# Twelve weight blocks multiplied as 512-column products, V and v blocks taken by twos, the first gain applied behind x^T

### Which function is being tuned?

```python
def first_block(x, ...):
    x = x + 0.5 * swiglu(rms_norm(x, ffn1_norm[l]), ffn1_wg[l], ffn1_wu[l], ffn1_wd[l])      # width 2816
    x = x + hybrid_mixer(rms_norm(x, mix_norm[l]), ...)   # q, k, v, u_f and two gates from one w_in;
                                     # Fourier branch and differential attention, 4 heads; merged @ w_out
    x = x + 0.5 * swiglu(rms_norm(x, ffn2_norm[l]), ffn2_wg[l], ffn2_wu[l], ffn2_wd[l])
    return rms_norm(x, final_norm)

def gmlp_mixer(h, w_in, ln_g, ln_b, w_s, b_s, w_out):
    u, v, z = jnp.split(h @ w_in, 3, axis=-1)             # 2048 wide each
    v = layer_norm(jax.nn.gelu(v), ln_g, ln_b)
    mixed = einsum(w_s masked, v by groups of 128 tokens) + b_s
    y = jax.nn.gelu(u) * mixed * jax.nn.silu(z)
    return y @ w_out

def second_block(x, ...):
    x = x + gmlp_mixer(rms_norm_2(x, a_norm_g[0]), ...)
    k, v = jnp.split(rms_norm_2(x, g_kv) @ w_kv, 2, axis=-1)
    x = x + chunk_attention_mixer(rms_norm_2(x, b_norm_g[0]), k, v, b_w_qz, b_rel_bias, b_w_out)  # 16 heads
    return rms_norm_2(x, final_norm_g)
```

### What was edited?

`wide_to_features` takes a source for x^T, and is used for 12 more blocks: q, k and uf of the mixer's first half; z and u of the gated MLP's first two slices; k, q and z of the chunked attention's first slice, k and q of its second. Their right halves are copied by ScalarE and their left halves added by VectorE, into the tiles that the plain copies filled (q with its scale in both steps); silu and gelu of the four MLP blocks then read SBUF instead of PSUM. In the V product of the gated MLP, two blocks are multiplied together for token tile 1; the chunked attention's v blocks 2 and 3 stand next to each other and are multiplied as a pair for both tiles, with one more SBUF tile. At the start the gain of the first norm is not broadcast to 128 partitions by a 0.5 MB load: 8 rows of 128 are loaded, transposed, and multiplied in where VectorE copies x^T out of PSUM; the second half row of tile 0 is squared by VectorE; all four x^T banks go through `XTF`. `bias_prepare` comes after the lo parts of the first pass.

The diff, cut to its core:

```diff
-BLOCKS += [("chunk", k, i) for k, i in (("v", 0), ("v", 1), ("k", 0), ("q", 0), ("z", 0), ("k", 1), ("q", 1), ("v", 2),
-                                        ("z", 1), ("bout", 0), ("k", 2), ("q", 2), ("z", 2), ("k", 3), ("v", 3), ("q", 3),
+BLOCKS += [("chunk", k, i) for k, i in (("v", 0), ("v", 1), ("k", 0), ("q", 0), ("z", 0), ("k", 1), ("q", 1), ("v", 2), ("v", 3),
+                                        ("z", 1), ("bout", 0), ("k", 2), ("q", 2), ("z", 2), ("k", 3), ("q", 3),
                                         ("z", 3), ("bout", 1), ("bout", 2), ("bout", 3))]
...
-PAIR0 = {"mixin": 1, "ffn2": 2, "vgate": 3, "chunk": 7}
-
-WIDE = [("ffn2", "gate", 1)] + [("ffn2", k, i) for i in range(2, NF) for k in ("gate", "up")]
-WIDE += [("gmlp", k, i) for i in range(2, 7) for k in ("z", "u")] + [("gmlp", "z", 7)]
+PAIR0 = {"mixin": 1, "ffn2": 2, "vgate": 3, "chunk": 7, "chunk2": 8}
+
+WIDE = [("mixin", k, 0) for k in ("q", "k", "uf")] + [("ffn2", "gate", 1)] + [("ffn2", k, i) for i in range(2, NF) for k in ("gate", "up")]
+WIDE += [("gmlp", k, i) for i in range(0, 7) for k in ("z", "u")] + [("gmlp", "z", 7)]
+WIDE += [("chunk", "k", 0), ("chunk", "q", 0), ("chunk", "z", 0), ("chunk", "k", 1), ("chunk", "q", 1)]
...
+        def load_gain_first(engine):
+
+            engine.dma_start(G8, T[GAINS[0]][0].rearrange("(k p) -> k p", p=P)).then_inc(S["gain0"], 16)
...
-        def wide_to_features(pe, b, banks, free):
+        def wide_to_features(pe, b, banks, free, x=None):
             n = NTH[b]
             wh, wl = v3(HI[n % NHL][:, :], KD), v3(LO[n % NHL][:, :], KD)
-            x4 = XT_ALL[:, :].rearrange("p (c k t) -> p c k t", c=2, k=KD)
+            x4 = (x or XT_ALL)[:, :].rearrange("p (c k t) -> p c k t", c=2, k=KD)
             for f, bank in enumerate(banks):
...
             busy(pe, 13)
+            pe.wait_ge(S["gain0"], 16)
+            pe.transpose(ACC[1][:, 0:KD], G8, IDENT[0:KD, 0:KD]).then_inc(S["gc_ps"], 1)
             transposes(pe, 0, 0)
...
         def m_scores(pe, j):
-            pe.wait_ge(S["m_q"], j + 1)
-            pe.wait_ge(S["m_k"], j + 1)
+            if j:
+                pe.wait_ge(S["m_q"], j)
+                pe.wait_ge(S["m_k"], j)
+            else:
+                pe.wait_ge(*summed(("mixin", "q", 0), 1))
+                pe.wait_ge(*summed(("mixin", "k", 0), 1))
...
+            pe.wait_ge(S["lo"], n + 3)
+            wide_to_features(pe, ("mixin", "q", 0), (G, ACC[0]), ((S["xt_lo"], 8), (S["xt_lo"], 8)))
+            pe.wait_ge(S["lo"], n + 4)
+            wide_to_features(pe, ("mixin", "k", 0), (U, ACC[2]), ((S["xt_lo"], 8), (S["res"], 4)))
+            pe.wait_ge(S["lo"], n + 5)
+            wide_to_features(pe, ("mixin", "uf", 0), (R, M), ((S["xt_lo"], 8), (S["m_v"], 1)))
+            m_scores(pe, 0)
...
-            one_to_tokens(pe, n + 2, ACC[3], 0, 1).then_inc(S["used"], 1)
             pe.wait_ge(S["lo"], n + 4)
             one_to_tokens(pe, n + 3, ACC[1], 1, 0).then_inc(S["pair0"], 1)
-            one_to_tokens(pe, n + 3, ACC[3], 1, 1).then_inc(S["used"], 1)
+            pair_to_tokens(pe, n + 2, ACC[3], XT, 1).then_inc(S["used"], 2)
...
             for i in range(2):
-                n = NTH["gmlp", "z", i]
-                pe.wait_ge(S["lo"], n + 1)
-                pe.wait_ge(S["silu"], H0["gmlp"] + i)
-                to_features(pe, n, G, XT).then_inc(S["used"], 1)
+                z, u = ("gmlp", "z", i), ("gmlp", "u", i)
+                pe.wait_ge(S["lo"], NTH[z] + 1)
+                wide_to_features(pe, z, (G, R), [summed(("gmlp", "z", 0), f) if i else (S["xt_lo"], 16) for f in range(2)])
                 if i == 1:
                     mix(0, M)
-                pe.wait_ge(S["lo"], n + 2)
-                pe.wait_ge(S["act_b"], ACT_B0["gmlp"] + i)
-                to_features(pe, n + 1, U, XT).then_inc(S["used"], 1)
+                pe.wait_ge(S["lo"], NTH[u] + 1)
+                wide_to_features(pe, u, UB[i], (summed(("gmlp", "u", 0), 0) if i else (S["xt_lo"], 16), (S["a_v"], 5 + i)))
             mix(1, M)
-            contract(pe, "gmlp", 0)
+            contract_ready(pe, "gmlp", 0)
+            contract_part(pe, "gmlp", 0, 0)
+            pe.wait_ge(*summed(("gmlp", "u", 1), 1))
+            contract_part(pe, "gmlp", 0, 1).then_inc(S["used"], 1)
...
-            pe.wait_ge(S["b_k"], i + 1)
-            pe.wait_ge(S["b_q"], i + 1)
+            if i < 2:
+                pe.wait_ge(*summed(("chunk", "k", i), 1))
+                pe.wait_ge(*summed(("chunk", "q", i), 1))
+            else:
...
-            project("k", 0, G, XK)
-            pe.wait_ge(S["xt_lo"], 24)
-            project("q", 0, U, XT)
-            pe.wait_ge(S["b_v"], 1)
-            project("z", 0, M, XT)
+            def wide(b, banks, free, x=None):
+                pe.wait_ge(S["lo"], NTH[b] + 1)
+                wide_to_features(pe, b, banks, free, x)
+
+            wide(("chunk", "k", 0), WK[0], [(S["xt_lo"], 16 + 4)] * 2, XK_ALL)
+            wide(("chunk", "q", 0), WQ[0], [(S["xt_lo"], 24)] * 2)
+            wide(("chunk", "z", 0), WZ, ((S["b_v"], 1), (S["xt_lo"], 24)))
             b_scores(pe, 0)
-
-            project("k", 1, ACC[0], XK)
-            project("q", 1, ACC[1], XT)
+            wide(("chunk", "k", 1), WK[1], ((S["b_v"], 2), summed(("chunk", "q", 0), 0)), XK_ALL)
+            wide(("chunk", "q", 1), WQ[1], (summed(("chunk", "q", 0), 1), summed(("chunk", "z", 0), 1)))
             b_pT(pe, 0)
-            pe.wait_ge(S["b_sz"], 1)
-            project("v", 2, M, XK)
+            pe.wait_ge(S["lo"], n + 9)
+            pair_to_tokens(pe, n + 7, M, XK, 0).then_inc(S["pair0"], 1)
+            pe.wait_ge(*summed(("chunk", "k", 1), 0))
+            pair_to_tokens(pe, n + 7, ACC[1], XK, 1).then_inc(S["used"], 2)
...
-            pe.wait_ge(S["b_sz"], 3)
-            project("v", 3, M, XK)
             b_pT(pe, 2)
             pe.wait_ge(S["b_pTa"], 4 + 1)
             project("q", 3, U, XT)
-            pe.wait_ge(S["b_v"], 4)
+            pe.wait_ge(S["b_sz"], 3)
             b_pv(pe, 2)
             b_scores(pe, 3)
...
+        def rows_first(dve, t):
+            c = RS_COL["norm", 0, t][0]
+            dve.wait_ge(S["rsqrt"], RS_ORDER.index(("norm", 0, t)) + 1)
+            for n in range(2):
+                dve.tensor_scalar(XN[:, half_row(t, n)], X[:, half_row(t, n)], ST[:, c:c + 1], None,
+                                  ALU.mult).then_inc(S["xn"], 1)
+
+        def xf(b):
+            return v3(XTF[:, b * 512:(b + 1) * 512], 4)
+
+        def xt_first(dve, b):
+            dve.wait_ge(S["xt_ps"], b + 1)
+            dve.tensor_tensor(xf(b), v3(XBANK[b][:, :], 4), fbc(GC[:, 4 * (b % 2):4 * (b % 2) + 4], P),
+                              ALU.mult).then_inc(S[f"xf{b}"], 1)
...
         def xt_hi_first(act, b):
             act.wait_ge(S[f"xf{b}"], 1)
-            act.activation(xt_dst(XT[0], b), v3(XTF[:, b * 512:(b + 1) * 512], 4), ACT.Copy).then_inc(S["xt_hi"], 1)
+            act.activation(xt_dst(XT[0], b), xf(b), ACT.Copy).then_inc(S["xt_hi"], 1)
...
-        def wide_act(act, b, banks, dst, f):
+        def wide_act(act, b, banks, dst, f, scale=1.0):
             if f:
                 act.wait_ge(S["used"], NTH[b] + 1)
             else:
                 act.wait_ge(S["wide"], NTHW[b] + 1)
-            act.activation(dst[:, f * TOK:(f + 1) * TOK], banks[f][:, TOK:512], ACT.Copy).then_inc(S["wide_r"], 1)
+            act.activation(dst[:, f * TOK:(f + 1) * TOK], banks[f][:, TOK:512], ACT.Copy,
+                           scale=scale).then_inc(S["wide_r"], 1)
...
+            for f in range(2):
+                wide_act(act, ("mixin", "q", 0), (G, ACC[0]), QT1, f, DH ** -0.5)
             hi(act, n + 6)
-            m_k_act(act, 0)
+            for f in range(2):
+                wide_act(act, ("mixin", "k", 0), (U, ACC[2]), KT1, f)
             hi(act, n + 7)
-            m_uf_act(act, 0)
+            for f in range(2):
+                wide_act(act, ("mixin", "uf", 0), (R, M), UF, f)
...
+        def wide_q(dve, b, banks, dst, f):
+
+            dve.wait_ge(S["wide_r"], 2 * NTHW[b] + f + 1)
+            o = dst[:, f * TOK:(f + 1) * TOK]
+            dve.scalar_tensor_tensor(out=o, in0=banks[f][:, 0:TOK], scalar=DH ** -0.5, in1=o, op0=ALU.mult,
+                                     op1=ALU.add).then_inc(S["wide_sum"], 1)
...
-                if bias and i == 0:
-                    bias_prepare(dve)
...
+                if bias and i == 0:
+                    bias_prepare(dve)
...
-            for c in range(4, 8):
-                lo(dve, n + c)
+            lo(dve, n + 4)
+            lo(dve, n + 5)
+            for f in range(2):
+                wide_q(dve, ("mixin", "q", 0), (G, ACC[0]), QT1, f)
+            lo(dve, n + 6)
+            for f in range(2):
+                wide_dve(dve, ("mixin", "k", 0), (U, ACC[2]), KT1, f)
+            lo(dve, n + 7)
+            for f in range(2):
+                wide_dve(dve, ("mixin", "uf", 0), (R, M), UF, f)
...
```

(205 more changed lines are left out.)

46 lines of the change are left out of this document (20 added, 26 removed).

### What does the profiler show before the change?

One profiled execution on the slowest core, in us unless ns is written; L12 is line 12 of the kernel. 1 busy time (PEld: TensorE's weight loads), 2 busy tenths in 40 slices (PEclk: granted clock), 3 DMA queues, 4 the chain that ended last, 5 costly groups with the idle time before them and its releaser, 6 DMA issues.

```text
span 868.0 us, 13560 instructions
## 1 busy us (share of the span) xinstructions
PE 859.5 (99%) x5648; PEld 783.9 (90%) x5648; DVE 609.3 (70%) x697; ACT 501.6 (58%) x658; POOL 60.9 (7%) x68
## 2 busy tenths in 40 slices
PE   8999999999999999999999999999999999999997
PEld 8999999998999999898888888989888898999995
DVE  6888988987587655765466468758777777666663
ACT  6667576656575434654454357547666665675653
POOL 0022313210000000000000000100000001000001
PEclk9999999999999999999999999999999999999999
DMA  9965656564643656466446546686656655854301
GB/s 310 314 208 177 193 190 194 174 215 148 216 146 108 220 172 206 166 205 231 173 156 229 197 146 194 208 270 212 216 185 213 219 169 166 263 178 153 122 1 49
DMA packets 124173, 163.10 MB, mean 188 GB/s; under 512 B 3920, under 2 KB 110928, under 8 KB 124112
## 3 DMA queue, kind: packets, MB, share of 16 engines
q1 hardware_dynamic: 122320, 155.41, 54.3%
q0 software_dynamic: 1504, 6.29, 2.3%
q10 hardware_dynamic: 288, 0.52, 0.2%
HBM read 161.17 MB, written 1.05 MB: 187 GB/s over the span
## 4 chain that ended last, share of the span: by engine, by line
PE 98%; DMA 0%; DVE 0%; POOL 0%; ACT 0%; issue 0%; POOLq 0%
PE pAcc L434 24%; PE pG L361 5%; PE pG L363 5%; PE pG L362 5%; PE pU L361 5%; PE pU L362 5%; PE pU L363 5%; PE pG L378 3%; PE pR L378 3%; PE pU L378 3%; PE pM L378 3%; PE pG L381 2%; PE pAcc L413 2%; PE pAcc L412 2%; PE pAcc L414 2%; PE pU L381 2%
## 5 line engine op out<-in xcount | busy, mean ns | idle before, releaser
L318 DVE TENSOR_TENSOR lo<-raw,hi 128x2048 fp32r<-128x2048 f32 x131 | 298.4, 2288 | 92.9 <-ACT hi L313 92.9
L313 ACT ACTIVATE hi<-raw 128x2048 fp32r<-128x2048 f32 x140 | 265.4, 1906 | 22.0 <-PE pR L363 6.7
L361 PE MATMUL pU<-xT,hi 128*128 128x256 f32 x344 | 98.0, 285 | 0.0
L363 PE MATMUL pU<-xT,lo 128*128 128x256 f32 x344 | 97.4, 283 | 0.0
L362 PE MATMUL pU<-xT,hi 128*128 128x256 f32 x344 | 97.4, 283 | 0.0
L361 PE MATMUL pG<-xT,hi 128*128 128x256 f32 x296 | 84.0, 284 | 0.0
L362 PE MATMUL pG<-xT,hi 128*128 128x256 f32 x296 | 83.8, 283 | 0.0
L363 PE MATMUL pG<-xT,lo 128*128 128x256 f32 x296 | 83.8, 283 | 0.0
L1055 ACT ACTIVATE h_hi<-h 128x512 fp32r<-128x512 f32 x28 | 17.7, 632 | 110.8 <-PE pAcc L434 104.8
L434 PE MATMUL pAcc<-hi,h_hi 128*128 128x512 f32 x240 | 74.8, 393 | 0.0
L434 PE MATMUL pAcc<-lo,h_hi 128*128 128x512 f32 x240 | 74.3, 390 | 0.0
(11 more groups left out here) (476 smaller groups left out, 1885.7 us busy)
## 6 DMA issues: line engine op xcount, KB each, us to landing
raw<-in_a_w_in SPq DMA_DIRECT2D x24, 1024.0 KB, 5.3
raw<-in_ffn_wd SPq DMA_DIRECT2D x22, 1024.0 KB, 5.5
raw<-in_ffn_wg SPq DMA_DIRECT2D x21, 1024.0 KB, 5.3
raw<-in_ffn_wu SPq DMA_DIRECT2D x21, 1024.0 KB, 6.1
raw<-in_w_in SPq DMA_DIRECT2D x16, 1024.0 KB, 5.4
raw<-in_a_w_out SPq DMA_DIRECT2D x8, 1024.0 KB, 5.0
raw<-in_w_kv SPq DMA_DIRECT2D x8, 1024.0 KB, 5.5
raw<-in_b_w_qz SPq DMA_DIRECT2D x8, 1024.0 KB, 5.5
```

Source lines behind the costliest of these rows:

```text
L313: act.activation(HI[n % NHL][:, :], RAW[n % NRAW][:, :], ACT.Copy).then_inc(S["hi"], 1)
L318: dve.tensor_tensor(LO[n % NHL][:, :], RAW[n % NRAW][:, :], HI[n % NHL][:, :].bitcast(f32), ALU.subtract).then_inc(S["lo"], 1)
L361: pe.matmul(o, wk, xh, start=(k == 0), stop=False)
L363: end = pe.matmul(o, wl[:, k0 + k, f * P:(f + 1) * P], xh, start=False, stop=(k == nk - 1))
```

### How fast was the old version?

| | before |
|---|---|
| time, median of 3 | 869.87 us (869.86 to 869.98) |
| time of the profiled execution, and its span | 869.84 us, 868.0 us |
| PE busy | 859.5 us, 99% |
| PEld busy | 783.9 us, 90% |
| DVE busy | 609.3 us, 70% |
| ACT busy | 501.6 us, 58% |
| POOL busy | 60.9 us, 7% |
| granted clock of TensorE, mean | 0.999 |
| chain that ended last | PE 98% |
| waits of PE: for IDENT, for the first normalised rows | 1.5 us, 0.9 us |
| DMA | 163.10 MB, 188 GB/s over the span |

### What did the forecast say?

The prediction took TensorE to bound the kernel nearly everywhere, so a shorter instruction stream shortens the run. Its savings, 2.2 + 0.3 + 0.4 + 0.7 = 3.6 us, gave 866.3 us; it predicted 866.4 us, range 865.0 to 868.4.

### Faster or slower?

The kernel needs nearly the same time, 0.31% less.

The changed kernel takes 867.15 us (median of 8 runs, 866.99 to 867.65) against 869.87 us: 2.7 us less, a ratio of 0.9969 with a 95% interval of 0.9958 to 0.9980. The profiled execution of after took 867.3 us, its span is 865.5 us against 868.0.

A forecast was written before the change was run, and what follows sets the result against it.

The forecast's parts named there:

- The four terms of the sum: Forecast savings: 12 widened blocks 2.2 us, gated MLP's V pair 0.3, chunked attention's v pair 0.4, start 0.7.
- The way to the slower side: Sums queue behind VectorE's softmax passes and lo parts; chunked attention and start make TensorE wait: 871.5 us.

### Why was the prediction right, and where its sizes were off?

The prediction was that TensorE bounds the kernel, that a product of 512 columns costs less than two of 256, and that the extra copies and sums fit beside it, for 866.4 us in a range of 865.0 to 868.4. Measured are 867.15 us, 2.7 us less than before where 3.5 was forecast. The four terms of the sum came to 3.6 us; by the traces 2.5 came, and what is missing is mostly in two of them.

**The main cause of the gain is the cost per instruction of TensorE in the 12 widened blocks**: 1.9 of the 2.5 us that the last matmul moved. With those products issued as two of 256 columns, and banks, copies, sums and order left as in the change, the kernel took 869.3 us instead of 867.15, and the stretch behind the start was 1.89 us longer.

The forecast for these blocks was 2.2 us, at 0.17 to 0.20 us a block; it came to 1.88. The seven blocks in the mixer and the MLP gave 1.24 us, 0.18 each. The five of the chunked attention gave 0.64: its q and z blocks 0.17 to 0.18 each as elsewhere, its two k blocks only 0.07 and 0.05. The k blocks read an x^T that starts 32 bytes past a multiple of 64, and there a wide product steps by 0.233 us and a narrow one by 0.117, so almost nothing is left to gain. With its region moved by 32 bytes a k block that is still narrow went from 5.68 to 5.76 us and a widened one from 5.70 to 5.67: the missing gain is in the quick narrow form more than in a slow wide one.

That sums and copies would fit beside a block held: VectorE is busy 9.4 us more, and no new wait of TensorE is listed behind the start. The way to the slower side, 2 us of waiting in each of two or three places for 871.5 us, did not come about. One wait that the list does not show is at the start, 0.45 us for the second token tile's x^T.

The V pair of the gated MLP, for one token tile, was put at 0.3 us and gave 0.34. **The v pair of the chunked attention was put at 0.4 us and gave 0.01, which is the step that failed.** Its two blocks took 11.38 us as narrow products and take 11.36 as a pair. The prediction saw that its narrow matmuls might be faster and put that down to a shared stationary operand; it is the start address. Narrow products that share a stationary operand in the same way, but read the x^T that starts at a multiple of 64 bytes, step by 0.120 us and not 0.117. With the last two SBUF regions moved by 32 bytes, and nothing else changed, the wide steps of exactly this pair went from 0.234 to 0.227 us and one tile of it from 5.68 to 5.53 us. The narrow form of the pair was not run at the moved address; at 0.120 us a step its 96 products would take 11.5 us, against 11.08 measured for the pair, which as an estimate gives back the 0.4 us that were forecast.

The new start (squares on two engines, the gain applied behind x^T) was put at 0.7 us kept out of about 1 us. The first transposes came 0.48 us earlier (7.02 against 7.50) and the second pass 0.23 us earlier; by the medians, putting the old start back costs 0.6 us, by the traces 0.3. In three other executions with the new start the first transposes came at 6.67 to 6.79 us, 0.7 to 0.8 earlier, and in the two of them with all of it the second pass came 0.33 and 0.46 us earlier. What was mis-sized is how much reaches TensorE: in the profiled execution x landed later (its first square starts at 4.65 us against 4.35; in those three executions at 4.31 to 4.38), and the gain adds a pass of VectorE in front of the second token tile's parts. With the gain left out for that tile, the 0.45 us that TensorE waits there are gone, and where x lands alike the second pass starts 0.41 us earlier; the medians do not separate it (866.99 against 867.15 us).

The Trainium skill, TensorE: Matmul & The Clock Gate, section Back-to-back issue gap, gives N/2.4 + 2.5 ns for the isolated gap of a warm matmul of N columns. As an estimate from it, two products of 256 columns cost 2.5 ns more than one of 512. The trace agrees in sign, not in size: 0.240 against 0.227 us, 13 ns.

### What carries over to other kernels?

Where TensorE has no waits left, merging two products of the same weights into one of 512 columns is a small gain (0.18 us a block here), and next to none for operands whose narrow products are quick already; read it from the starts of the timeline for the very operands that will be merged, not for others of the same shape. Sum such gains by stage and look afterwards at how far ahead each stage's first matmul is: that shows a term that gave nothing, which the total hides. A step moved off one engine at the start is worth only what the next data or the next hand-over between engines lets through.

### What did the runs show of the hardware?

An operand that starts 32 bytes past a multiple of 64 changes TensorE's pace in both directions: 0.234 instead of 0.227 us for 512 columns, 0.117 instead of 0.120 for 256. With 512 columns this is shown for the stationary operand (the v blocks and the last product's h parts); as the moving one, in the two widened k blocks, the median step was 0.232 to 0.233 us with either start, and a block gave only 0.02 to 0.03 us. With 256 columns the 32-byte gap shows it for the moving operand (k blocks, Fourier and attention parts). The Trainium skill, SBUF — State Buffer, section Operand start alignment, asks for a start at a multiple of the element size. Both starts in these runs are such multiples for 4-byte elements, and the kernel ran with either. The granted clock was 0.998 to 0.999 in the profiled executions, so it has no part in this.
